# Hybrid attention and MoE step: cached key pages as 64 rows of 4 KB, two sequences stacked in the partitions

## The diff under test

- The key cache is laid out as 64 rows (the dims of a head) of 8 heads by 128 positions: a key page is 64 rows of 4 KB. The pages of a pair's first sequence go to partitions 0 to 63 of two half places, those of the second to partitions 64 to 127. The number of bytes, of loads and of places is the same. Value pages stay 128 rows of 2 KB.
- A column tile of the page scores now holds two heads of both sequences, and the queries are laid out by head with the other sequence's half zero. The number of matmuls and their shapes stay.
- The rows of the scores are thus ordered by head, then by sequence. The transposed weights are copied out of PSUM in two strided parts, back in the order by sequence; in differential attention one small matmul (one column) brings the row factors into that order.
- Sample queries and new keys are stored in a scratch tensor of their own and loaded by head during the projection. Two loads of 256 KB at the start of differential attention and 16 small copies on DVE fall away.
- 16 places instead of 14 are loaded in the projection. In the DVE order, the three small steps for the row factors move ahead of the last values.

```diff
-        sp.dma_start(t.page_rows[:, place, e, :, :], src[bass.ds(page, 1), :, :].rearrange("a k n -> (a k) n"))\
-          .then_inc(t.page_loaded[place], 16)
+        if name == "keys":
+            dst = t.page_rows[HEAD * e:HEAD * e + HEAD, place, :, :, :].rearrange("p e b n -> p (e b n)")
+        else:
+            dst = t.page_rows[:, place, e, :, :].rearrange("p b n -> p (b n)")
+        sp.dma_start(dst, src[bass.ds(page, 1), :, :].rearrange("a k n -> (a k) n")).then_inc(t.page_loaded[place], 16)
...
-        cache = cache.reshape(n_pool, PAGE, 2, KIND_BLOCKS, P)
-        host["cache_kT_" + name] = cache[:, :, 0].transpose(0, 3, 2, 1).reshape(n_pool, P, HALF_W)
+        cache = cache.reshape(n_pool, PAGE, 2, KIND_HEADS, HEAD)
+        host["cache_kT_" + name] = cache[:, :, 0].transpose(0, 3, 2, 1).reshape(n_pool, HEAD, KIND_HEADS * PAGE)
...
-AHEAD_PAGES = 14
+AHEAD_PAGES = 16
...
+            def load_by_head(kind, role):
+                stored = staged[[s for s in turned if s[1] == PT and GROUPS[s[0]] == (kind, role)][0]]
+                sp.wait_ge(qkT_stored[stored % 3], 16 * (stored // 3) + 16)
+                src, dst = (t.sample_kT, t.new_kT) if role == "k" else (t.sample_qT_rows, t.sample_qT)
+                for e in range(PAIR):
+                    for u in range(2):
+                        sp.dma_start(dst[HEAD * e:HEAD * e + HEAD, kind * KIND_HEADS + u:(kind + 1) * KIND_HEADS:2, :, :]
+                                     .rearrange("p b i n -> p b (i n)"),
+                                     src[HEAD * u:HEAD * u + HEAD, kind * KIND_BLOCKS:(kind + 1) * KIND_BLOCKS, e, :])\
+                          .then_inc(by_head_loaded, 16)
...
-                    sp.dma_start(q_in[:, :, :], t.qT[:, :, SEQ:SEQ + N_SAMPLE]).then_inc(q_in_loaded, 16)
...
-                    sp.dma_start(t.new_kT[:, :, :], t.kT[:, :, SEQ:SEQ + N_SAMPLE]).then_inc(t.new_kT_loaded, 16)
...
-                            e, b = c // 2, 2 * (c % 2) + part
-                            rows = slice(COL_TILE * c, COL_TILE * (c + 1))
+                            h, rows = 2 * c + part, slice(COL_TILE * c, COL_TILE * (c + 1))
...
-                                keys = pages[:, :, e, b, :]
-                            last = pe.matmul(out, q_block[:, e, b, :], keys, start=(part == 0), stop=(part == 1))
+                                keys = pages[:, :, h, :]
+                            last = pe.matmul(out, q_block[:, h, :], keys, start=(part == 0), stop=(part == 1))
...
+                    if kind == DIFF and s == D_PAGES - 1:
+                        pe.wait_ge(zeroed, 1 + PAIR)
+                        pe.wait_ge(sinv.sem, sinv.after(it, 2))
+                        last = pe.matmul(sO_ps[:, 2 * P:2 * P + 1], pair_first[:, :], sstat[:, 3:4], start=True, stop=True)
...
-                        dve.tensor_copy(sT[:, pages[0]:pages[-1] + 1, :], blocks_of("turn", it, g)[:, 0:len(pages), :])\
-                           .then_inc(read("turn", it, g), 1)
+                        cols = blocks_of("turn", it, g)[:, 0:len(pages), :]
+                        dve.tensor_copy(by_pair(sT[:, pages[0]:pages[-1] + 1, :], 0), of_pair(cols, 0))
+                        dve.tensor_copy(by_pair(sT[:, pages[0]:pages[-1] + 1, :], 1), of_pair(cols, 1)).then_inc(read("turn", it, g), 1)
```

More of the change, by code:

```diff
@@ L146, in project @@
         staged = {step: n for n, step in enumerate(s for s in steps if s in turned or s in in_cols)}
+        by_head_after = {(2, 3): (0, "k"), (3, 3): (0, "q"), (4, 3): (1, "k"), (5, 2): (1, "q")}
         row_stores = [[s for s in in_rows if in_rows[s] % 3 == u and GROUPS[s[0]][1] != "q"] for u in range(3)]
@@ L181, in project @@
         tr_done, tr_kept = sem("kT_in_psum"), sem("kT_kept")
+        by_head_loaded = sem("sample_by_head_loaded")
         low_taken = sem("sample_low_products_taken")
@@ L240, in store_turned @@
                     kind, role = GROUPS[g]
-                    rows = P if tile < PT else N_SAMPLE
-                    sp.dma_start((t.kT if role == "k" else t.qT)[:, kind * 4:kind * 4 + 4, tile * P:tile * P + rows],
-                                 qkT[:, n % 3, 0:4 * rows].rearrange("p (b c) -> p b c", c=rows)).then_inc(qkT_stored[n % 3], 16)
+                    if tile == PT:
+                        sp.dma_start((t.sample_kT if role == "k" else t.sample_qT_rows)[:, kind * 4:kind * 4 + 4, :, :],
+                                     qkT[:, n % 3, 0:4 * N_SAMPLE].rearrange("p (b e n) -> p b e n", b=4, e=PAIR))\
+                          .then_inc(qkT_stored[n % 3], 16)
+                        return
+                    sp.dma_start((t.kT if role == "k" else t.qT)[:, kind * 4:kind * 4 + 4, tile * P:(tile + 1) * P],
+                                 qkT[:, n % 3, :].rearrange("p (b c) -> p b c", c=P)).then_inc(qkT_stored[n % 3], 16)
                 def store_columns(step):
@@ L268, in _ @@
                     for n, step in enumerate(of_group[g]):
+                        if (g, n) in by_head_after:
+                            load_by_head(*by_head_after[g, n])
                         if g == len(GROUPS) - 1:
@@ L286, in _ @@
                 tables.loads_done(sp)
+                sp.wait_ge(by_head_loaded, 16 * 4 * PAIR * 2)
             @block.gpsimd
@@ L392, in keep_turned @@
                         dve.wait_ge(qkT_stored[m % 3], 16 * (m // 3))
-                    scale, cols = HEAD ** -0.5 if GROUPS[step[0]][1] == "q" else 1.0, 4 * live(step[1])
-                    dve.tensor_scalar_mul(qkT[:, m % 3, 0:cols], tr_ps[:, n % 3, 0:cols], scale).then_inc(tr_kept, 1)
+                    scale = HEAD ** -0.5 if GROUPS[step[0]][1] == "q" else 1.0
+                    if step[1] < PT:
+                        dve.tensor_scalar_mul(qkT[:, m % 3, :], tr_ps[:, n % 3, :], scale).then_inc(tr_kept, 1)
+                        return
+                    out = qkT[:, m % 3, 0:4 * N_SAMPLE].rearrange("p (b e i n) -> p e b i n", b=4, e=PAIR, n=DEC_SEQ)
+                    src = tr_ps[:, n % 3, 0:4 * N_SAMPLE].rearrange("p (b i e n) -> p e b i n", b=4, e=PAIR, n=DEC_SEQ)
+                    dve.tensor_scalar_mul(out[:, 0, :, :, :], src[:, 0, :, :, :], scale)
+                    dve.tensor_scalar_mul(out[:, 1, :, :, :], src[:, 1, :, :, :], scale).then_inc(tr_kept, 1)
                 def fold_rows(step):
@@ L553, in keep @@
         return ctx.enter_context(nc.sbuf_tensor(name, shape, dt))
-    t.q_heads = keep("sample_q_by_head", [P, DEC_BATCH, BLOCKS, 2, DEC_SEQ])
+    t.sample_qT = keep("sample_q_by_head", [P, 2 * KIND_HEADS, TURNS, DEC_SEQ])
+    t.new_kT = keep("new_keys_by_head", [P, 2 * KIND_HEADS, TURNS, DEC_SEQ])
     t.near_dec = keep("near_bias_sample", [P, 2, PAGE + DEC_SEQ])
@@ L612, in spread @@
             rows = slice(DEC_SEQ * n, DEC_SEQ * (n + 1))
-            for kind, head in ((DIFF, n // 2 % H_DIFF), (STICK, H_DIFF)):
+            for kind, head in ((DIFF, n // PAIR // 2), (STICK, H_DIFF)):
                 sp.dma_start(t.near_dec[rows, kind, :], distances(t, head, DEC_SEQ, PAGE + DEC_SEQ))\
@@ L635, in zeros @@
         dve.memset(self.rb[0:N_BUCKETS, :], 0.0).then_inc(self.zeroed, 1)
-        dve.memset(self.t.q_heads[:, :, :, :, :], 0.0).then_inc(self.zeroed, 1)
     def widen(self, dve):
@@ L681 @@
 KIND_BLOCKS = BLOCKS // 2
+KIND_HEADS = 2 * KIND_BLOCKS
 COL_TILE = 32
@@ L766 @@
                 "ssaqataosqtssoaaoaqaaaoaotsqstsofsuuoaaaauooaaotaaataaotaoatazzaataf"),
[L767 to L770, removed]
+        "DVE": ("bsmsmmmqskmmkqmsmmmmksnkskqmkmtnkqqqqqqkkwmmtsbnsmssmmmnmtsmntstmnksmkukmmmtuwwsmmknsmmstmnmmnmtmsts"
+                "mqnskmtqsmmmqmqqnqssqmmumkqksrqkbsknwtmmtfsnumuwwmmsntmmmnmktkmtnsmsmtmqnmtmmsssqmnmsmqkqmqmqnqsqqtm"
+                "kkstkmssknmnukrkwttubmmsuwwmmnmsmmkfntmmktmsmkkmnmsmstkqknmssqmmtmnmqqqsmqrqtqkknqmskmswmfstusnumuww"
+                "mmmutnmtntnnrttf"),
         "ACT": ("qmmmssmqsomqmsommqmosqqmwmomomqqommqowswosssumsmmmqomqomossoosqsmmomqmmmosummomosmqoommomsmommussmom"
@@ L850, in head_places @@
     t.near_stick = ctx.enter_context(nc.sbuf_tensor("near_bias_stick", [P, NEAR], F32))
-    t.new_kT = ctx.enter_context(nc.sbuf_tensor("new_keys_T", [P, BLOCKS, N_SAMPLE], F32))
     t.new_v = ctx.enter_context(nc.sbuf_tensor("new_values", [P, 2, PAIR, KIND_BLOCKS, P], F32))
-    t.new_kT_loaded = ctx.enter_context(nc.semaphore("new_keys_T_loaded"))
     t.new_v_loaded = [ctx.enter_context(nc.semaphore(f"new_values_loaded{u}")) for u in range(2)]
@@ L972, in attention @@
         o_ps = ps("o_ps", [P, BANK])
-        q_block = sb("q_by_block", [P, PAIR, KIND_BLOCKS, COL_TILE])
+        q_block = sb("q_by_head", [P, KIND_HEADS, COL_TILE])
         if kind == DIFF:
             sS = sb("sample_scores", [P, KEYS])
-            sstat = sb("sample_stats", [P, 6])
+            sstat = sb("sample_stats", [P, 7])
+            pair_first = sb("rows_by_pair", [P, P])
             speak = sb("sample_peaks", [P, S_GROUPS])
@@ L983, in attention @@
```

(73 more changed lines are left out.)

## What the kernel has to compute

```python
def diff_attention(q, k, v, ...):            # 4 heads: two score maps of 64 dims each, values of 128
    s = einsum('bqhcd,bkhcd->bchqk', q, k) * HEAD_DIM ** -0.5
    p = softmax(where(mask, s + bias, -inf))
    w = p[:, 0] - lam * p[:, 1]
    o = einsum('bhqk,bkhe->bqhe', w, v)      # then a norm per head

def stick_breaking_attention(q, k, v, ...):  # 8 heads of 64 dims
    z = einsum('bqhd,bkhd->bhqk', q, k) * HEAD_DIM ** -0.5
    log_rest = where(mask, log_sigmoid(-z), 0)
    suffix = cumsum(log_rest, reverse=True) - log_rest
    a = where(mask, exp(log_sigmoid(z) + suffix), 0)
    o = einsum('bhqk,bkhd->bqhd', a, v)

past_d = cache_kv_diff[:, :, l][page_table]  # 16 pages of 128 positions per sequence
past_s = cache_kv_sb[:, :, l][page_table]
```

## The kernel as it stood

| | before |
|---|---|
| median of three runs | 1257.79 us |
| the profiled execution's own time | 1256.45 us |
| its span | 1254.6 us |
| PE busy | 1146.7 us (91%) |
| DVE busy | 723.7 us (58%) |
| ACT busy | 592.2 us (47%) |
| moved by DMA | 306.37 MB, mean 244 GB/s |
| granted TensorE clock, mean | 0.97 |

### Its profile

One profiled execution on the slowest core, in us unless ns is written; L12 is line 12 of the kernel. 1 busy time (PEld: TensorE's weight loads), 2 busy tenths in 40 slices (PEclk: granted clock), 3 DMA queues, 4 the chain that ended last, 5 costly groups with the idle time before them and its releaser, 6 DMA issues. The chain is left out here.

```text
span 1254.6 us, 23126 instructions
## 1 busy us (share of the span) xinstructions
PE 1146.7 (91%) x7593; PEld 798.0 (64%) x7593; DVE 723.7 (58%) x1078; ACT 592.2 (47%) x1015; POOL 139.5 (11%) x163
## 2 busy tenths in 40 slices
PE   5999999999688999978999999997599999999992
PEld 4877788887445555534655567876266666667771
DVE  6732112220267776658899987443566666666664
ACT  6520122201176776737658554232165555556654
POOL 0100000000011111100000000000123222333311
PEclk8999999999799999989999999999699999999997
DMA  7532334217699999999999946442689999865476
GB/s 267 178 108 71 94 132 128 91 43 252 206 368 381 328 367 377 379 384 380 384 366 379 389 149 186 156 135 98 266 301 358 371 378 291 234 174 107 101 218 193
DMA packets 155135, 306.37 MB, mean 244 GB/s; under 512 B 24359, under 2 KB 49354, under 8 KB 150922
## 3 DMA queue, kind: packets, MB, share of 16 engines
q1 hardware_dynamic: 144762, 271.33, 60.2%
q0 software_dynamic: 9216, 33.56, 11.3%
q10 hardware_dynamic: 1040, 0.00, 0.0%
HBM read 308.31 MB, written 53.67 MB: 289 GB/s over the span
## 5 line engine op out<-in xcount | busy, mean ns | idle before, releaser
L333 PE MATMUL proj_ps<-w_in_split,x_T_hi 128*128 128x512 f32 x608 | 190.8, 402 | 9.1 <-DVE w_in_split L384 9.1
L2564 DVE TENSOR_TENSOR w_gate_up_split<-w_gate_up,w_gate_up_split 128x2048 fp32r<-128x2048 f32 x62 | 139.3, 2288 | 83.4 <-ACT w_gate_up_split L2622 83.4
L2515 PE MATMUL gate_up_ps<-w_gate_up_split,slot_rows_T 128*128 128x512 f32 x744 | 177.7, 394 | 3.3 <-DVE slot_rows_T L2572 3.3
L2515 PEld LDWEIGHTS gate_up_ps<-w_gate_up_split,slot_rows_T 128*128 128x128 f32 x744 | 137.4, 188 | 32.2 <-DVE slot_rows_T L2572 4.5
L333 PEld LDWEIGHTS proj_ps<-w_in_split,x_T_hi 128*128 128x128 f32 x608 | 115.6, 190 | 37.1 <-issue 9.0
L501 ACT ACTIVATE proj_rows<-proj_ps,mean_squares 128x512 f32<-128x512 f32 x32 | 22.1, 689 | 221.7 <-PE proj_ps L333 208.1
L2622 ACT ACTIVATE w_gate_up_split<-w_gate_up 128x2048 fp32r x62 | 115.3, 1912 | 4.4 <-DMA w_gate_up<-in_w_up 3.1
L2537 PE MATMUL expert_out_ps<-w_down,expert_act_T 128*128 x256 | 115.3, 593 | 0.2 <-issue 0.2
L1190 PE MATMUL turns_and_scores_ps<-head_kT,head_qT 64*128 64x512 f32 (+3 forms) x384 | 86.0, 538 | 18.1 <-DMA head_kT<-scratch_kT 10.4
L333 PE MATMUL proj_ps<-w_in_split,x_T_lo 128*128 128x512 f32 x256 | 102.3, 400 | 0.0
L1784 PE MATMUL mix_out_ps<-w_out_split,oT_split 128*128 128x512 f32 x420 | 101.2, 396 | 0.3 <-DVE w_out_split L1923 0.3
(11 more groups left out here) (260 smaller groups left out, 1777.0 us busy)
## 6 DMA issues: line engine op xcount, KB each, us to landing
w_gate_up<-in_w_gate SPq DMA_DIRECT2D x34, 1024.0 KB, 8.2
w_gate_up<-in_w_up SPq DMA_DIRECT2D x34, 1024.0 KB, 10.0
w_down<-in_w_down SPq DMA_DIRECT2D x34, 1024.0 KB, 12.0
pages<-in_cache_v_d SPq DMA_DIRECT2D x128, 256.0 KB, 5.9
pages<-in_cache_kT_s SPq DMA_DIRECT2D x128, 256.0 KB, 5.5
pages<-in_cache_v_s SPq DMA_DIRECT2D x128, 256.0 KB, 5.8
pages<-in_cache_kT_d SPq DMA_DIRECT2D x100, 256.0 KB, 5.9
w_in_now<-in_w_in SPq DMA_DIRECT2D x48, 256.0 KB, 3.1
```

The costliest lines, as they stand in the source:

```text
L333: last = pe.matmul(pj_ps[:, n % PJ_BANKS, :], h[:, k, at], w[g % 2][:, k, :], start=(k == 0 and m == 0), stop=(k == KC - 1 and m == len(pa ...
L2515: last = pe.matmul(gu_ps[:, u, :], xT[:, u, a, k, :], gu_split[:, u, b, k, :], start=(k == 0 and m == 0), stop=(k == KC - 1 and m == 2))
L2564: dve.tensor_tensor(gu_split[:, u, 1, at, :].rearrange("p k (c n) -> p k c n", c=2), raw[:, at, :, :], gu_split[:, u, 0, at, :].bitcast(F3 ...
```

## Expected

The prediction took DMA to bound the kernel where the change acts, with TensorE close behind. About 32 us of price for half-span key pages less 14 us of gains gave +18 us, so 1275 us, range 1238 to 1340.

## Measured

The kernel after takes 1406.66 us, the median of four runs (1386.67 to 1411.27), against 1257.22 us for the kernel before (four runs, 1254.94 to 1257.86). The change makes the kernel slower by about 11%, or 149 us between the medians.

A forecast was written before the change was run, and what follows sets the result against it.

The forecast's parts named there:

- a chance of 0.53: Whole kernel: the forecast's chance that the change makes it slower, against 0.40 for faster and 0.07 for within 0.2%.
- a sum of +18 us: Whole kernel: about 32 us of price for key pages in 64 partitions, less 14 us of gains.
- DMA bounds attention, and a dearer load comes through almost whole: Attention, 580 to 620 us: DMA share 1.05 at 380 GB/s, PE close behind, busy 37.08 of 40 us.
- A transfer of 64 partitions moves about 231 GB/s, so a key page costs 1.13 us: Key page loads: rate read from a 128 KB store at the projection's end; 0.44 us more per page.
- a third of the full price of 100 us is paid: 32 us: Key page loads: some eight queued loads let drifting engines work on both halves at once, so about 32 us is paid.
- The full price counts 224 key pages only: Key pages loaded behind the early ones: 224 at 0.44 us more each make 100 us.
- Gains of 14 us: longer rows 10, four loads moved ahead 3, small loads gone 1: Key loads 0.05 us cheaper each, 10 us; four loads moved into the projection, 3; two 256 KB loads made small, 1.
- The split copies of the transposed weights fit into the room of DVE and ACT: Transposed weights copied out in two strided halves: a few us of DVE and ACT, which have room.

## Review

### Why the prediction was wrong: the half span was rightly feared, and its price put far too low

The main cause of the outcome is the span of partitions of a key page: 64 neighbouring partitions, one half, where it was all 128. With that alone changed in the kernel before, the time rose from 1259.78 to 1396.95 us; with the key pages loaded into all 128 partitions again and all else of the change kept, it fell from 1406.66 to 1256.75 us. A page that lands in one half holds the DMA engines for longer, attention was already bound by DMA, and so nearly the whole price reached the end. Of the forecast, the direction held, but it was only just favoured, with a chance of 0.53 and a sum of +18 us; the measured change is +149 us.

Point by point:

- **DMA bounds attention, and a dearer load comes through almost whole.** Right. The DMA share was 1.04 over 350 to 700 us before and 1.02 after, while the rate fell from 374 to 260 GB/s. From 330 to 860 us the kernel after moved 139.69 MB by DMA in 530 us; at 374 GB/s that would be 373 us. By this estimate the DMA engines needed 157 us more, and the end of attention came 147 us later.
- **A transfer of 64 partitions moves about 231 GB/s, so a key page costs 1.13 us.** Right in kind and near in size. The figure was read from one store of 128 KB at the end of the projection before. Where the kernel after loads its first pages, for the two halves in turn, the trace shows it for loads. Its DMA view from 300 to 318 us (GB/s in 40 slices, totals, issues with median us to landing):

```profile
GB/s 237 218 228 219 255 219 378 410 232 282 237 200 255 209 264 219 232 355 405 264 237 228 237 228 255 219 209 273 296 382 332 209 237 264 200 255 200 228 291 269
...
pages_ahead<-in_cache_kT_d SPq DMA_DIRECT2D x16, 256.0 KB, 7.2
out_new_kvs<-proj_rows SPq DMA_DIRECT2D x3, 256.0 KB, 7.0
```

  The floor of 200 to 264 GB/s, about 230 in the mean, is read as the key pages. The three short peaks up to 410 match in number the three stores from 128 partitions among them. The Trainium skill, "SBUF — State Buffer", section "Door 1: The DMA port swizzle", says that the rate of a transfer depends on how many of 16 ports its partitions reach, that partitions 0 to 63 reach only 8 of them, and that it measured 196 GB/s for these against 328 for all 128 at 1 MiB. This case agrees in kind, and its own numbers are higher: about 230 GB/s for loads into one half in this trace, and 374 in the kernel before, over all 128. The run with the key rows spread over even and odd partitions, which by that section's map reach all 16, moved 348 GB/s, where the same rows in one half moved 260.
- **Neighbouring pages go to different halves, a queue of eight loads lets the engines drift apart, and so a third of the full price of 100 us is paid: 32 us.** This is the step that failed, and the term that it mis-sized is the 32 us. The span alone cost 137 us. No overlap of the halves shows: the early key pages go to the two halves in turn, with 7.2 us from issue to landing, so several are in flight at once, and yet their rate is about 230 GB/s, the 231 of the lone store from one half. Of the 105 us between 32 and 137, 68 are the two thirds that were taken off the 100 us for this overlap; where the other 37 come from is the next point. The Trainium skill, "SBUF — State Buffer", section "Can I just issue two DMAs to hit both halves?", says that two concurrent transfers, one at partition 0 and one at 64, were only 6% faster than a single one, as all share the same 16 engines. By that rule next to nothing of the price is saved, and these runs agree.
- **The full price counts 224 key pages only.** This is why even the full 100 us were too few. Where the loads change between four to six key pages and two value pages, the whole stream runs at the keys' rate. Windows of the kernel after:

```profile
639.00:660.00 21.00, 15.03 (x164) 7.27 (x164) 8.95 (x13) 10.01 (x17) 0.00 (x0) 0.84 1.05 226
632.00:637.00 5.00, 4.53 (x58) 2.84 (x54) 4.11 (x7) 2.97 (x9) 0.00 (x0) 1.00 1.06 372
```

  The second line's stretch lies about 15 us, the time to landing there, behind the start of the issue of ten value pages in a row (618 to 630 us), and shows the full rate. The first lies behind the mixed issues, and shows 226 GB/s though about a third of its pages are value pages. So the value pages between keys don't get their own rate back in this stretch. That they make up the whole 37 us isn't shown, and what slows them inside the queue stays open.
- **Gains of 14 us: longer rows 10, four loads moved ahead 3, small loads gone 1.** Over-sized. With the key pages as 128 rows of 2 KB in all partitions again and all else of the change kept, the kernel took 3.0 us less than before; with rows of 4 KB over all 128 partitions, one transfer for two pages, 7.4 us less. These are single runs, and the runs of the kernel before alone lie over 5 us, so the 3.0 us and the 4.4 us between the two aren't clear of noise. The 4.4 us are all that the longer rows and the halved number of transfers gave together. The rate rose from 371 to 376 GB/s over 350 to 700 us.
- **The split copies of the transposed weights fit into the room of DVE and ACT.** Right: DVE's busy time went from 723.7 to 727.1 us, ACT's from 592.2 to 593.9, and without the half span the kernel took 1256.75 us, no more than before.

### What to carry to other kernels

Where DMA bounds a stage, look at which partitions each transfer touches before you look at the length of its rows: here rows twice as long bought about 4 us, not clear of noise, and halving the partitions cost 137. Splitting data over two transfers, one to each half, isn't the same as one transfer over both; if 64 rows must be loaded, spread them over all partitions with a stride (1267.61 us here, against 1406.66 in one half), or load the two halves in one transfer (1252.4 us). A store or load of this shape that already stands somewhere in the trace shows the price beforehand, and where nothing proves an overlap, reckon with the full price, and with a part of it for the transfers that share the queue.

### What the runs showed of the hardware

- The queue's slowness is shared. In the kernel after, the unchanged value pages of differential attention took 10.2 us from issue to landing, against 5.9 before.
- The time to issue a load on SyncE differs by form. Durations of the issues in the kernel after (shortest, median, longest in ns), then in the kernel before with two rows of 2 KB of a key page in each of 64 partitions:

```profile
L956 SPq DMA_DIRECT2D pages<-in_cache_kT_s x128: 468/469/1766, 587.9 to 830.1; - x128
L956 SPq DMA_DIRECT2D pages<-in_cache_v_s x128: 332/336/9677, 618.4 to 866.1; - x128
```

```profile
L930 SPq DMA_DIRECT2D pages<-in_cache_kT_s x128: 598/599/2296, 585.9 to 823.9; - x128
```

  A load of 64 rows of 4 KB took 469 ns to issue and one with two rows in each partition 599, against 336 for a value page of 128 rows of 2 KB. With about 1.13 us of DMA time for a page (256 KB at 231 GB/s), issuing was not the limit. Some value loads took up to 9.7 us to issue, which fits a queue that was full.
- The granted clock fell from 0.99 to 0.86 over 350 to 700 us in the kernel after, and to the same 0.86 in the kernel before with only the span changed, though both keep PE busy for over 70% of the stretch. The falls follow pauses of PE. Three windows of the kernel after:

```profile
430.00:435.00 5.00, 1.87 (x16) 1.42 (x14) 4.57 (x13) 2.98 (x8) 0.74 (x2) 1.00 1.06 248
435.00:440.00 5.00, 3.26 (x21) 1.44 (x22) 0.12 (x1) 0.38 (x1) 0.00 (x0) 0.56 1.05 320
...
480.00:485.00 5.00, 1.23 (x4) 0.50 (x4) 1.57 (x5) 0.00 (x0) 0.00 (x0) 0.50 0.33 117
```

  PE was busy for 1.87 of 5 us at a granted clock of 1.00 (2.4 GHz), and the next 5 us show 0.56, for the most part the lower level of 1.2 GHz. The last window stands at the end of the longest wait (17.5 us), at 0.50, the lower level throughout.
